# Latent attention: the turned outputs move into the bank of the maxima, and the value accumulator has a bank of its own

### What does this kernel compute?

```python
def blocked_attention(q, k, v, scale):          # Q_BLOCK = 128
    ...
    def one(qi):
        s = jnp.einsum('bqhd,bkhd->bhqk', qi, k).astype(jnp.float32) * scale
        p = jax.nn.softmax(s, -1).astype(v.dtype)
        return jnp.einsum('bhqk,bkhd->bqhd', p, v)
...
    o_m = blocked_attention(qm, jnp.concatenate([kc, km], 1), jnp.concatenate([vc, vm], 1), MLA_SCALE)
```

### What does the change do?

The row sums and the turned outputs of `back` go to columns 256 to 385 of `t_ps_m`, so that `t_ps_o` holds the value accumulator alone. The waits follow the banks: the value products of a pair wait for the copy of the pair before (`o_moved`) and no longer for its normalisation (`out_done`); the turn of the minima waits for the normalisation, and `back` for the copied maxima and the normalisation before. `back` moves from behind the second score block of a step to behind the fourth, `normalise` from behind the third turn to ahead of the fourth, `lowest` ahead of the first turn. `lift` stands at the same place of ScalarE's order as before. There are six buffers of turned probabilities in place of four.

```diff
@@ -2055,13 +2055,13 @@
     W = P // Q
     KEYS = n_tiles * W
     HALF = n_tiles // 2
-    SLOTS, N_RAW, N_T = 3, 3, 4
+    SLOTS, N_RAW, N_T = 3, 3, 6
     HP = N_MLA // 2
     pairs = [(t, hp) for t in range(NQ) for hp in range(HP)]
     n_pairs = len(pairs)
     n_units = 2 * n_pairs
     LAG_T, LAG_V = 2, 4
-    n_steps = n_units + LAG_V + 3
+    n_steps = n_units + LAG_V + 1
     with ExitStack() as mem:
         def sb(name, shape):
             return mem.enter_context(nc.sbuf_tensor(name, shape, F32))
@@ -2091,9 +2091,9 @@
         turned, value_done, o_moved, spread_done, back_done, out_done = (
             core.sem(f"t_{n}") for n in ("turned", "value_done", "o_moved", "spread_done", "back_done", "out_done"))
 
-        def ended(u):
-
-            return (u - LAG_V - 2) // 2 if u >= LAG_V + 2 and u % 2 == 0 and (u - LAG_V - 2) // 2 < n_pairs else None
+        def pair_at(u, lag):
+
+            return (u - lag) // 2 if u >= lag and (u - lag) % 2 == 0 and (u - lag) // 2 < n_pairs else None
 
         with nc.Block() as block:
             @block.sync
@@ -2157,10 +2157,10 @@
                     nc.scalar.activation(oT[:, :], ps_o[:, 0:P], ACT.Copy).then_inc(o_moved, 1)
 
                 for u in range(n_steps):
-                    if ended(u) is not None:
-                        lift(ended(u))
                     if 0 < u <= n_units:
                         exp(u - 1)
+                    if pair_at(u, LAG_V + 1) is not None:
+                        lift(pair_at(u, LAG_V + 1))
 
             @block.vector
             def _(dve):
@@ -2189,12 +2189,12 @@
                 def normalise(o):
                     t, hp = pairs[o]
                     dve.wait_ge(back_done, o + 1)
-                    nc.vector.reciprocal(rsum[:, :], ps_o[:, 2 * P:2 * P + 2])
+                    nc.vector.reciprocal(rsum[:, :], ps_m[:, 3 * P:3 * P + 2])
                     if t > 1 and hp == 0:
 
                         dve.wait_ge(out_sent[t % 2], 16 * (t // 2))
                     dve.drain()
-                    nc.vector.tensor_tensor(out[:, t % 2, 2 * hp:2 * hp + 2, :], ps_o[:, P:2 * P].rearrange("p (h e) -> p h e", e=HD),
+                    nc.vector.tensor_tensor(out[:, t % 2, 2 * hp:2 * hp + 2, :], ps_m[:, 2 * P:3 * P].rearrange("p (h e) -> p h e", e=HD),
                                             rsum[:, :].unsqueeze(2).broadcast_to([P, 2, HD]), ALU.mult).then_inc(out_done, 1)
 
                 dve.wait_ge(ident_in, 16)
@@ -2204,12 +2204,12 @@
                     for j in range(Q):
                         if u < n_units:
                             move(u, j)
+                        if j == 0 and 0 < u <= n_units:
+                            lowest(u - 1)
+                        if j == Q - 1 and pair_at(u, LAG_V + 2) is not None:
+                            normalise(pair_at(u, LAG_V + 2))
                         if 0 <= u - LAG_T < n_units:
                             turn(u - LAG_T, j)
-                        if j == 0 and 0 < u <= n_units:
-                            lowest(u - 1)
-                        if j == 2 and ended(u) is not None:
-                            normalise(ended(u))
 
             @block.tensor
             def _(pe):
@@ -2234,6 +2234,9 @@
                     pe.wait_ge(score_moved, Q * u + Q)
                     if u > 0:
                         pe.wait_ge(top_done, u)
+                    if u >= LAG_V + 2:
+
+                        pe.wait_ge(out_done, (u - LAG_V - 2) // 2 + 1)
                     nc.tensor.transpose(ps_m[0:Q, 0:P], part[:, u % 2, :], ident[:, :]).then_inc(part_turned, 1)
 
                 def turn_low(u):
@@ -2249,7 +2252,7 @@
                         pe.wait_ge(turned, 2 * Q * (i + 1))
                         if i > 0:
 
-                            pe.wait_ge(out_done, i)
+                            pe.wait_ge(o_moved, i)
                     for k in range(half * HALF, (half + 1) * HALF):
                         for e in range(2):
                             mm = nc.tensor.matmul(ps_o[HD * e:HD * e + HD, 0:P], keys.v[:, k, 2 * hp + e, 0:HD],
@@ -2258,14 +2261,17 @@
                     if half == 1:
                         mm.then_inc(value_done, 1)
 
-                def back(o):
+                def back(o, u):
 
                     pe.wait_ge(spread_done, o + 1)
                     pe.wait_ge(o_moved, o + 1)
+                    pe.wait_ge(top_done, min(u, n_units))
+                    if o > 0:
+                        pe.wait_ge(out_done, o)
                     for e in range(2):
-                        nc.tensor.matmul(ps_o[:, 2 * P + e:2 * P + e + 1], spread[:, o % 2, e, :, :].rearrange("p q c -> p (q c)"), ones[:, :],
+                        nc.tensor.matmul(ps_m[:, 3 * P + e:3 * P + e + 1], spread[:, o % 2, e, :, :].rearrange("p q c -> p (q c)"), ones[:, :],
                                          start=True, stop=True)
-                    nc.tensor.transpose(ps_o[:, P:2 * P], oT[:, :], ident[:, :]).then_inc(back_done, 1)
+                    nc.tensor.transpose(ps_m[:, 2 * P:3 * P], oT[:, :], ident[:, :]).then_inc(back_done, 1)
 
                 pe.wait_ge(ident_in, 16)
                 pe.wait_ge(filled, 1)
@@ -2275,10 +2281,10 @@
                             score(u, j)
                         if j == 0 and 0 < u <= n_units:
                             turn_part(u - 1)
-                        if j == 1 and ended(u) is not None:
-                            back(ended(u))
                         if j == 2 and 0 < u <= n_units:
                             turn_low(u - 1)
+                        if j == Q - 1 and pair_at(u, LAG_V + 2) is not None:
+                            back(pair_at(u, LAG_V + 2), u)
                     if LAG_V <= u < LAG_V + n_units:
                         multiply((u - LAG_V) // 2, u % 2)
```

### Where does the old version spend its time?

One profiled execution on the slowest core, in us unless ns is written; L12 is line 12 of the kernel. 1 busy time (PEld: TensorE's weight loads), 2 busy tenths in 40 slices (PEclk: granted clock), 3 DMA queues, 4 the chain that ended last, 5 costly groups with the idle time before them and its releaser, 6 DMA issues. The chain is left out here.

```text
span 6507.1 us, 154864 instructions
## 1 busy us (share of the span) xinstructions
PE 5646.8 (87%) x66428; PEld 3472.0 (53%) x66428; DVE 3135.2 (48%) x7054; ACT 1854.2 (28%) x4224; POOL 804.4 (12%) x896
## 2 busy tenths in 40 slices
PE   5999995888896599997989999868889956999979
PEld 1444443888664355554434444458885633555544
DVE  0233333444564477775313333344446554777733
ACT  0111111333353244442111111123324422444411
POOL 0000001443230000000000000034323200000000
PEclk9999997999998799998999999979999977999989
DMA  7211112222211100002431111132212111000033
GB/s 249 97 48 52 48 49 83 83 82 76 75 54 35 42 15 13 12 13 84 145 135 51 48 56 52 45 102 76 80 54 82 49 37 33 11 13 14 11 137 118
DMA packets 336608, 416.23 MB, mean 64 GB/s; under 512 B 103638, under 2 KB 263638, under 8 KB 334926
## 3 DMA queue, kind: packets, MB, share of 16 engines
q1 hardware_dynamic: 317040, 332.27, 15.8%
q0 software_dynamic: 18864, 74.33, 3.5%
q10 hardware_dynamic: 48, 0.05, 0.0%
HBM read 263.23 MB, written 143.33 MB: 62 GB/s over the span
## 5 line engine op out<-in xcount | busy, mean ns | idle before, releaser
L585 PE MATMUL a_ps_p<-a_w,a_hT 128*128 128x512 f32 (+1 forms) x3808 | 1605.3, 582 | 0.6 <-DVE a_hT L439 0.6
L585 PEld LDWEIGHTS a_ps_p<-a_w,a_hT 128*128 128x128 f32 x3808 | 720.5, 190 | 847.7 <-issue 820.5
L2229 PE MATMUL t_ps_s<-l_kT_all,t_qT 96*32 96x288 f32 x12288 | 887.1, 414 | 15.2 <-DMA t_qT<-mla_q 15.2
L2171 DVE CUSTOM_DVE_ANT_0 t_raw<-t_ps_s,t_zero 128x576 f32<-128x576 f32 x768 | 566.3, 737 | 323.3 <-PE t_ps_s L2229 310.5
L2149 ACT ACTIVATE t_raw<-t_raw,t_top 128x576 f32<-128x576 f32 x768 | 586.0, 764 | 15.7
L2187 DVE STREAM_TRANSPOSE t_probsT<-t_raw 128x576 f32<-128x576 f32 x768 | 587.7, 766 | 0.1
L397 ACT ACTIVATE a_proj<-a_ps_p 128x512 f32<-128x512 f32 (+1 forms) x238 | 139.4, 586 | 1321.5 <-PE a_ps_p L585 1315.0
L2255 PE MATMUL t_ps_o<-t_probsT,l_v_all 128*64 128x128 f32 x6912 | 422.0, 276 | 77.8 <-DVE t_out L2197 77.8
L2527 PE MATMUL e_ps_y<-e_w,e_mT 128*128 128x512 f32 x1088 | 476.2, 596 | 13.8 <-DMA e_w<-w_out 13.8
L2229 PEld LDWEIGHTS t_ps_s<-l_kT_all,t_qT 96*32 96x32 f32 x12288 | 334.8, 110 | 286.2 <-issue 53.2
L2255 PEld LDWEIGHTS t_ps_o<-t_probsT,l_v_all 128*64 128x64 f32 x6912 | 379.4, 138 | 167.5 <-DVE t_probsT L2187 122.9
(11 more groups left out here) (296 smaller groups left out, 8416.7 us busy)
## 6 DMA issues: line engine op xcount, KB each, us to landing
s_feat<-conv_rwkv SPq DMA_DIRECT2D x68, 704.0 KB, 5.2
m_w<-w_mod SPq DMA_DIRECT2D x12, 2048.0 KB, 8.0
a_w<-w_in SPq DMA_DIRECT2D x12, 2048.0 KB, 18.7
conv_rwkv<-a_cv SPq DMA_DIRECT2D x34, 640.0 KB, 3.0
feat_attn<-a_fT SPq DMA_DIRECT2D x34, 576.0 KB, 3.5
a_x<-stream SPq DMA_DIRECT2D x34, 512.0 KB, 3.7
e_x<-stream POOLq DMA_DIRECT2D x34, 512.0 KB, 6.1
e_mix<-mix_tok SPq DMA_DIRECT2D x34, 512.0 KB, 5.5
```

The source lines that it names most:

```text
L585: mm = nc.tensor.matmul(ps_p[c % 4][:, 0:hi - lo], hT[:, k, :], w[:, k, lo:hi], start=(k == 0), stop=(k == KD - 1))
L2171: nc.vector.tensor_tensor_reduce(raw[:, u % N_RAW, j, :, :], ps_s[:, n % SLOTS, :, 0:HALF * W], zero[:, :, :], -1.0, 3.0e38, ALU.add, ALU. ...
L2229: mm = nc.tensor.matmul(ps_s[rows, n % SLOTS, a, 0:HALF * W], qT[:, t % 2, 2 * hp + e, j * W:(j + 1) * W], kT[:, a * HALF:(a + 1) * HALF, ...
```

### What were the times without the change?

| what | value |
|---|---|
| time, median of 3 | 6496.98 us (6496.91 to 6500.18) |
| profiled execution, its own time | 6508.53 us |
| span of its trace | 6507.1 us |
| mean granted TensorE clock | 0.944 |
| score products, L2229 | 887.1 us busy, 12288 matmuls |
| value products, L2255 | 422.0 us busy, 6912 matmuls |
| idle before the value products | 77.8 us, ended by `t_out` of L2197 |

### What did the forecast say?

TensorE was taken to bound the latent attention. Wait 0.88 plus unbroken scores 0.05 make 0.93 us a pair, 88 us over 95 intervals; 6497 - 88 = 6409, with a little for a stall 6412 us, range 6400 to 6434.

### What happened to the run time?

Run time went down by 1.5%.

The changed kernel takes 6400.39 us, median of 4 runs (6392.83 to 6407.37), against 6498.58 us, median of 4, for the kernel before: a ratio of 0.9848, 95% interval 0.9831 to 0.9865, 98 us less. The profiled execution's span is 6391.4 us at a mean granted clock of 0.945. The forecast was 85 us less, in a range from 6400 to 6434 us.

A forecast was written before the change was run, and what follows sets the result against it.

The forecast's parts named there:

- The main cause: Latent attention, value products: their wait behind VectorE's normalisation goes away, worth 0.88 us a pair.
- That the wait lay on the path: Latent attention: TensorE is the limit, busy 189.42 of 200 us; its wait before the value products, 0.83 us each, counts.
- That the six buffers remove no wait: Turned probabilities: six buffers instead of four remove no wait that the trace shows; no gain entered.
- The step that failed: Second and third score blocks run on unbroken once `back` moves: about 0.1 us, entered as 0.05 us a pair.
- The allowance for a new stall: TensorE at `back`, ahead of the value products: a little added for a new stall, from 6409 to 6412 us.
- The rival in which TensorE waits there for the copied maxima: `back` holds TensorE before the value products about 1.1 us a pair, for maxima or VectorE: 6517 us; slower 0.03.
- The sum: Whole latent attention: 0.88 and 0.05 make 0.93 us a pair; 95 intervals in both layers give 88 us.

### Why was the prediction right in its cause and short by 13 us?

**The main cause.** In the kernel before, TensorE was the engine that set the pace of the latent attention, busy 189.42 of 200 us, and it stood still once in each pair of heads: the value products of a pair waited until VectorE had normalised the outputs of the pair before, because those outputs lay in the bank that the products write. The products began at 2663.91, right behind the normalisation at 2663.48, though the last score block before them, begun at 2661.92, lets what follows begin 1.11 us later, at 2663.03: a wait of 0.88 us. (The trace lets the block itself end a little later and calls 0.81 us of it idle; 0.81 us in each of the 13 pairs of those 200 us is all the idle time that TensorE had.) With the turned outputs in another bank they wait for ScalarE's copy instead, long done by then, and begin 1.03 us before the normalisation does (2656.54 against 2657.57). The wait is gone, and the page's idle time before the value products went from 77.8 us to 0.0. A pair went from 15.29 to 14.26 us, the two stretches of latent attention together from 1480.3 to 1381.8 us, 98.5 us less, against 98 us in the medians. With the row sums and the turn of the outputs put back in their old place, so that TensorE worked in the order of the kernel before but without the wait, a pair took 14.42 us: the wait alone is worth 0.87 us of the 1.03.

The Trainium skill's page "PSUM — Partial Sum Buffer", section "PSUM bank collisions raise a hardware error", says that two engines may not use the same bank in the same group of 32 partitions at once, one writing and the other reading, be it at other addresses; no run here tried it.

**That the wait lay on the path** was predicted, and shown: with the wait for the normalisation put back into the changed kernel the value products began 1.46 us later, the kernel took 6674.50 us in a single run and a pair 17.07, 2.81 more; what it took beyond the 1.46 is told in the last section. The wait is longer there than it was before the change, since the turn of the outputs now stands just ahead of the products.

**That the six buffers remove no wait** was predicted, and shown: with four buffers, and the fold of the minima at its old place on VectorE, the kernel took 6398.46 us, and a pair 14.27.

**The step that failed** is the size of one term: what it is worth that the second and the third score block of a step run on without `back` between them. The prediction put it at about 0.1 us in the text and entered 0.05 us a pair in the sum; it is 0.15. It could have been read from the trace of before. The unit with `back` took 8.51 us there and the other 6.78, 1.73 less; the prediction named 0.70 us for `back` and 0.88 for the wait, and the 0.15 that are left are the break. These lines of the timeline of the kernel before show it directly:

```profile
2652.05 2.15 PE L2229 MATMUL t_ps_s<-l_kT_all,t_qT 96*32 96x288 f32 x32
...
2654.13 0.24 PE L2243 MATMUL t_ps_m<-t_ident,t_low 4*32 4x4 f32 x8
...
2658.83 1.18 PE L2229 MATMUL t_ps_s<-l_kT_all,t_qT 96*32 96x288 f32 x16
...
2659.94 0.60 PE L2266 MATMUL t_ps_o<-t_ones,t_spread 128*128 128x1 f32 x4
...
2660.64 1.18 PE L2229 MATMUL t_ps_s<-l_kT_all,t_qT 96*32 96x288 f32 x16
...
2661.75 0.15 PEld L2243 LDWEIGHTS t_ps_m<-t_ident,t_low 4*32 4x32 f32 x8 [0.47 <-issue]
```

Two score blocks that follow each other take 2.08 us from start to the next instruction (2652.05 to 2654.13); two that are interrupted take 1.11 each (2658.83 to 2659.94, 2660.64 to 2661.75), 2.22 in all. By these lines a break costs 0.14 us, and 0.15 by the two units, beside the time of what breaks in. Moving the row sums and the turn from between the second and third score block to the seam between the fourth block and the value products, where there is a break anyway, saves one in a pair. Two runs show the price in both directions: with the row sums and the turn put back between the second and third block, the wait still gone, a pair took 14.42 us and the kernel 6415.78; with one more break taken out of the changed kernel, by moving a fold product behind the fourth block, a pair took 14.13 us and the kernel 6388.21. Per pair that is 0.16 more and 0.13 less.

The Trainium skill, "TensorEngine Tiling (Array Packing)", section "Tiling Modes", says that a change of the tiling mode drains TensorE. The trace agrees in that a block followed by anything else takes 1.11 us in the lines above and one followed by its like 0.97 (2.08 less 1.11); it doesn't tell the drain from the mere end of overlap.

**The allowance for a new stall** of TensorE ahead of the row sums, 3 us in all, was not needed: in the changed trace they start 1.11 us behind the start of the last score block, as the other products do behind such a block. The rival in which TensorE waits there for the copied maxima, with 6517 us, did not come about either.

**The sum** is thus 0.88 + 0.15 = 1.03 us a pair, where the prediction had 0.93, and nothing is taken off for a stall: 0.10 us a pair and the 3 us are nearly all of the 13 us that the forecast was short. The prediction also counted 95 intervals between pairs; two layers of 48 pairs have 94, as many as the trace counts waits. 94 times 1.03 is 97 us. The other 1.7 of the 98.5 us lie outside the steady pairs and were not broken down; the kernel before lost time at the end of each layer too, as the last section shows.

### What carries over to other kernels?

Where an accumulator and the outputs of the step before share a bank, and the kernel's waits go by banks as here, the next accumulation waits for everybody who still reads those outputs; give the accumulator a bank to itself and let it wait for its own copy only. On an engine that is hardly ever idle, the seams between kinds of matmul are time too: read from the timeline what a group takes alone and what it takes in a run of its like, and put short products where a seam is already. Where the whole time scatters by more than the effect (here the four executions of a kernel lie 15 to 24 us apart), the period of the inner loop in the trace still tells variants apart: it was 14.26 and 14.27 us in two kernels that should be alike, and 14.42 and 14.13 with a break more and a break fewer.

### What did the runs show of the hardware that had not been expected?

A wait can cost almost twice its length. In the kernel before, TensorE waited 0.81 us ahead of the value products, the granted clock stayed at 1.00, and 36 products took 2.12 us (2663.91 to 2666.03). With the wait put back into the changed kernel TensorE waited 1.39 us, the granted clock of the wait was 0.77 on average and that of the 36 products behind it 0.60, and these took 3.45 us; in the next stretch it was 1.00 again. It did so in each of the pairs looked at, and the granted clock of the stretch from 2400 to 2900 us was 0.90.

The kernel before shows the same once in each layer, at its end, where no score blocks are left; these are its first layer's last value products and the busy times of the same stretches (the granted clock is again the third figure from the end):

```profile
3012.15 5.71 PE L2255 MATMUL t_ps_o<-t_probsT,l_v_all 128*64 128x128 f32 x72 [1.51 <-DVE t_out L2197]
...
3019.78 4.15 PE L2255 MATMUL t_ps_o<-t_probsT,l_v_all 128*64 128x128 f32 x72 [0.72 <-DVE t_out L2197]
```

```profile
3012.15:3017.85 5.70, 5.70 (x72) 5.46 (x72) 3.17 (x5) 1.95 (x6) 1.27 (x3) 0.72 0.09 35
...
3019.78:3023.90 4.12, 4.12 (x72) 3.91 (x72) 0.00 (x0) 0.00 (x0) 0.00 (x0) 1.00 0.02 4
```

Behind a wait of 1.51 us the 72 products ran at a granted clock of 0.72 and took 5.71 us; behind the next wait, of 0.72 us, they ran at 1.00 and took 4.15. So the trace of before already held the price that the expectation for the wait put back left out. That the idle time brought the clock down is read from the order of the two in both kernels; no run varied its length alone.

The Trainium skill, "TensorE: Matmul & The Clock Gate", Part 1, gives the clock gate two states, 1.2 and 2.4 GHz; the 0.60 would then be a mean over a stretch that was mostly at the lower one. The products' time agrees with the mean: 2.12 / 0.60 is 3.5 us against 3.45 measured.
